# Two padding tensors removed and four small tensors placed elsewhere in SBUF

**Trace summary.** One profiled execution on the slowest core, in us unless ns is written; L12 is line 12 of the kernel. 1 busy time (PEld: TensorE's weight loads), 2 busy tenths in 40 slices (PEclk: granted clock), 3 DMA queues, 4 the chain that ended last, 5 costly groups with the idle time before them and its releaser, 6 DMA issues.

```text
span 2554.2 us, 33125 instructions
## 1 busy us (share of the span) xinstructions
PE 2515.3 (98%) x12268; PEld 2074.1 (81%) x12268; DVE 1343.9 (53%) x1955; ACT 750.1 (29%) x1032; POOL 371.1 (15%) x311
## 2 busy tenths in 40 slices
PE   8999999989999999999999999999999999999998
PEld 7888888765788888888888888888888778888887
DVE  7667656789487433554334443544217754433333
ACT  4112232368422221411111111322323642322223
POOL 2101023020120101311011011103001004111112
PEclk9999999999999999999999999999999999999999
DMA  6444435420344332232333322233332022332331
GB/s 200 148 135 148 138 114 130 97 71 18 99 130 134 99 99 91 91 108 91 99 99 99 99 83 66 66 99 94 91 104 75 17 66 83 99 99 85 98 93 70
DMA packets 372336, 250.38 MB, mean 98 GB/s; under 512 B 22864, under 2 KB 368528, under 8 KB 372240
## 3 DMA queue, kind: packets, MB, share of 16 engines
q1 hardware_dynamic: 372240, 249.10, 32.4%
HBM read 237.73 MB, written 2.10 MB: 94 GB/s over the span
## 4 chain that ended last, share of the span: by engine, by line
PE 90%; DVE 5%; ACT 2%; issue 1%; SPq 0%; DMA 0%; POOL 0%; DVEq 0%; ACTq 0%; POOLq 0%
PE PS L1003 24%; PE PS L1010 24%; PE PS L1005 24%; PE PS L978 3%; PE PS L979 3%; PE PS L981 3%; PE PS L1554 2%; PE PS L933 1%; PE PS L1546 1%; PE PS L1357 1%; DVE VA L1992 1%; PE PS L1190 1%; DVE WL L1971 1%; PE PS L1324 1%; PE PS L1507 0%
## 5 line engine op out<-in xcount | busy, mean ns | idle before, releaser
L1003 PE MATMUL PS<-NH,WH 128*128 128x512 f32 (+1 forms) x2112 | 615.4, 373 | 4.8 <-DVE WL L1971 2.4
L1005 PE MATMUL PS<-NH,WL 128*128 128x512 f32 (+1 forms) x2112 | 612.9, 371 | 0.0
L1010 PE MATMUL PS<-NL,WH 128*128 128x512 f32 (+1 forms) x2112 | 585.0, 372 | 0.0
L1971 DVE TENSOR_TENSOR WL<-RAW,WH 128x2048 fp32r<-128x2048 f32 (+1 forms) x187 | 466.8, 2496 | 104.7 <-ACT WH L1584 103.8
L1584 ACT ACTIVATE WH<-RAW 128x2048 fp32r<-128x2048 f32 (+1 forms) x187 | 355.7, 1902 | 488.7 <-PE PS L1010 481.2
L1010 PEld LDWEIGHTS PS<-NL,WH 128*128 128x128 f32 x2112 | 385.1, 188 | 71.3 <-POOL NL L2675 0.7
L1003 PEld LDWEIGHTS PS<-NH,WH 128*128 128x128 f32 x2112 | 381.9, 188 | 74.9 <-issue 7.0
L1005 PEld LDWEIGHTS PS<-NH,WL 128*128 128x128 f32 x2112 | 384.7, 188 | 70.7
L2633 POOL CAST HH<-VA 128x512 f32 (+2 forms) x88 | 60.9, 693 | 1292.9 <-DVE VA L2133 1292.9
L1658 ACT ACTIVATE SA<-PS 128x512 f32<-128x512 f32 x104 | 62.2, 598 | 627.3 <-PE PS L1010 596.5
L1003 PE MATMUL PS<-HH,WH 128*128 128x512 f32 (+1 forms) x820 | 235.5, 369 | 0.0
(11 more groups left out here) (357 smaller groups left out, 2545.0 us busy)
## 6 DMA issues: line engine op xcount, KB each, us to landing
RAW<-in_ffn_w_in SPq DMA_DIRECT2D x88, 512.0 KB, 4.6
MW<-in_w_mod SPq DMA_DIRECT2D x72, 512.0 KB, 3.4
RAW<-in_w_in SPq DMA_DIRECT2D x70, 512.0 KB, 4.0
RAW<-in_w_gate SPq DMA_DIRECT2D x44, 512.0 KB, 3.8
RAW<-in_w_up SPq DMA_DIRECT2D x44, 512.0 KB, 4.9
RAW<-in_w_down SPq DMA_DIRECT2D x32, 512.0 KB, 4.2
RAW<-in_ffn_w_out SPq DMA_DIRECT2D x32, 512.0 KB, 4.0
RAW<-in_w_out SPq DMA_DIRECT2D x16, 512.0 KB, 3.9
```

The costliest lines, as they stand in the source:

```text
L1003: pe.matmul(outs[half][x], w[half][0], xh(k), start=i == 0, stop=False)
L1005: pe.matmul(outs[half][x], w[half][1], xh(k), start=False, stop=False)
L1010: last = pe.matmul(outs[half][x], w[half][0], xl(k), start=False, stop=i == kn - 1)
L1971: dve.tensor_tensor(WL[1 - s][:, 0:cols], RAW[1 - s][:, 0:cols], WH[1 - s][:, 0:cols].bitcast(F32), ALU.subtract).then_inc(w_lo, 1)
```

**Timings so far.**

| | before |
|---|---|
| median of 3 runs | 2555.84 us (2555.73 to 2555.99) |
| the profiled execution's own time | 2555.99 us |
| its span | 2554.2 us |
| TensorE matmul busy | 2515.3 us (98%) |
| TensorE weight load busy | 2074.1 us (81%) |
| VectorE busy | 1343.9 us (53%) |
| ScalarE busy | 750.1 us (29%) |
| GpSimd busy | 371.1 us (15%) |
| share of the chain that ended last | PE 90%, DVE 5%, ACT 2% |

**Reference program.**

```python
def first_block(x, ...):
    for l in range(DEPTH):
        x = x + 0.5 * swiglu(rmsnorm(x, g_ffn1[l]), w1_gate[l], w1_up[l], w1_down[l])
        h = rmsnorm(x, g_mix[l])
        p = h @ w_in[l]
        qa, ka, va, qi, ki, wi, cq, ckv, kr = jnp.split(p, split_points, axis=-1)
        ...
        out_a = dsa_sparse_attention(qa, ka, va, qi, ki, wi)
        out_b = mla_attention(cq, ckv, kr, g_q_lat[l], g_kv_lat[l], w_uq[l], w_ukv[l], cos_b, sin_b)
        x = x + jnp.concatenate([out_a, out_b], axis=-1) @ w_out[l]
        x = x + 0.5 * swiglu(rmsnorm(x, g_ffn2[l]), w2_gate[l], w2_up[l], w2_down[l])
    return rmsnorm(x, g_final)

def second_block(x, c, ctx, c_ctx, ...):
    ...
        x = x + 0.5 * ml[2] * swiglu_2(modulate(rms_norm(x, norm1_g[layer]), ml[0], ml[1]), ...)
        cx = cx + 0.5 * mc[2] * swiglu_2(modulate(rms_norm(cx, norm1_g[layer]), mc[0], mc[1]), ...)
        ...
        y_conv_l = conv_branch(bg_l, cg_l, vc_l, conv_w[layer])
        o_l = latent_attention(q_l, k_all, v_all)
        x = x + ml[5] * merge_branches(y_conv_l, o_l, gt_l, ...)
        x = x + 0.5 * ml[8] * swiglu_2(modulate(rms_norm(x, norm3_g[layer]), ml[6], ml[7]), ...)
    return rms_norm(x, final_g)
```

**Patch.** HEAD and TAIL, two tensors that nothing reads or writes, are gone (128 and 64 bytes of each partition). GS and HG (160 and 96 bytes) are declared behind DEN instead of ahead of X. M8 and WI (32 and 256 bytes) are declared behind TB, ahead of the buffers of the index stage and PT, QB, KB and VB, instead of behind VB. All instructions are the same; their addresses differ.

```diff
-        GS, HG, HEAD = sb("GS", [P, 5, KD]), sb("HG", [P, 3, KD]), sb("HEAD", [P, 32])
         X = sb("X", [P, KD, T])
         xg = ExitStack()
         XG = sb("XG", [P, KD, T], F32, xg)
@@
         CV2 = sb("CV2", [P, KD, 2])
         MOD = sb("MOD", [P, NMOD * KD, 2])
         NM, DEN = sb("NM", [P, 4]), sb("DEN", [P, 4])
+        GS = sb("GS", [P, 5, KD])
+        HG = sb("HG", [P, 3, KD])
         RT = sb("RT", [P, 3 * NT])
         RF = sb("RF", [P, NT])
         QF, GX, eps2 = sb("QF", [P, KD]), sb("GX", [P, KD]), sb("eps2", [P, 1])
-        TAIL = sb("TAIL", [P, 16])
 
         ff = ExitStack()
         spare = ExitStack()
@@
         CM = sb("CM", [P, T], F32, a1)
         TB = sb("TB", [P, 2, T], F32, a1)
         PERM = NLF[:, 0:2, T:T + TC].rearrange("p a (b c) -> p a b c", b=2)
+        M8 = sb("M8", [P, 8], F32, a1)
+        WI = sb("WI", [P, NT, IDX_HEADS], F32, a1)
         early = ExitStack()
         QIH = sb("QIH", [P, 8, T - P], F32R, early)
         KIH, KIL = sb("KIH", [P, T], F32R, early), sb("KIL", [P, T], F32R, early)
@@
         PT = sb("PT", [P, NT * 8 * P], F32, a1)
         QB, KB = sb("QB", [P, 4, T], F32, a1), sb("KB", [P, 4, T], F32, a1)
         VB = sb("VB", [P, NT, HB, P], F32, a1)
-        M8, WI = sb("M8", [P, 8], F32, a1), sb("WI", [P, NT, IDX_HEADS], F32, a1)
         a1.close()
```

**Predicted.** The prediction took TensorE to bound the kernel nearly everywhere. Work counts summed to 0 us, and about 0.5 us was added for the risk in VectorE's index sums, giving 2556.3 us, range 2549 to 2566 us.

**Outcome.** New time over old: 1.0051, so slower.

With the change the kernel takes 2569.26 us (2568.82 to 2570.43), before it 2555.91 us. The ratio is 1.0051, with a 95% interval of 1.0037 to 1.0065: slower by about 13 us. The kernel before ran again beside each round of experiments and took 2557.47 us beside the first four and 2556.90 us beside the last two; their ratios are to these times, and the few executions of 2800 us and more, of either kernel, are left out of them.

What follows compares the result with a forecast made beforehand.

Steps and rivals of the forecast that it cites:

- no change as the likeliest case: Whole kernel: a time within 0.2% of before, chance 0.60; faster by over 0.2% had 0.15, slower by over 0.2% 0.25.
- TensorE bounds the kernel, and the change adds no wait, transfer or instruction: Whole kernel: TensorE busy 2515.3 of 2554.2 us; only starts inside a partition move, by count of work 0 us.
- as they vary today are not seen in TensorE's times: TensorE's main loops: rows of one shape reading different tensors agree within 2 ns, so the loops should keep their rate.
- the second comparison: TensorE's products with PT: 592 ns against V and 594 against VAP, taken as showing that starts do not matter.
- a term of 0 us: Whole kernel: by count of work the change sums to 0 us, and the main loops should keep their rate.
- the way to a slower time: TensorE's loops: new starts raise the 0.45 us step by 1%, some 20 us, to 2576 us; slower by over 0.2%: 0.25.
- the step of 0.45 us for two matmuls: Feed-forward stages: two 512-column matmuls take 0.45 us, above 0.427 at 2.4 GHz; placement could touch this small loss.
- the 0.5 us for the index sums: VectorE's 45 index sums with moved WI and VB: 5% more each would be 1.3 us; about 0.5 us added as risk.

**Why the prediction was wrong.**

The forecast was 2556.3 us, within 2549 to 2566, and no change as the likeliest case. Measured were 2569.26 us after 2555.91 before. Beside the runs with other placements told here the kernel before took 2557.5 or 2556.9 us. HH, YH, MH and NH are the high parts of activations, HL, YL, ML and NL their low parts; WH and WL hold the weights, high and low.

**The cause.** The loss of 13 us is TensorE's: with the changed placement, 512-column matmuls that follow one another with HH, HL, YH, YL, MH or ML moving start 233.3 ns apart in place of 226.7. 192 matmuls with MH and ML take 44.80 us in place of 43.52. What decides is the distance, modulo 256 bytes, between where the moving operand and the weights start in the partition: it was 0 and is now 192. Taking the 64-byte TAIL alone out of the kernel before brought the whole loss (2569.39 us). Putting it back into the changed kernel took the loss away (2557.89 us, not to be told from before). Moving activations and weights together by 64 bytes cost nothing (2557.92 us). Moving NH, NL and the weights by 64 bytes and leaving HH where it was slowed HH (2563.50 us). Moving HH and its kin 128 bytes away from the weights cost as much as the change (2571.85 us). Moving NH and NL alone away from the weights by 64 bytes slowed them instead and left HH as it was (2586.25 us).

**Right: TensorE bounds the kernel, and the change adds no wait, transfer or instruction.** Its busy time rose by 13.7 us (2515.3 to 2529.0), and so did the span (2554.2 to 2567.9), so each nanosecond per matmul came through in full.

**Wrong: that starts "as they vary today are not seen in TensorE's times".** The prediction compared 391 ns with NH, 391 with HH and 389 with MH moving, and took them for tensors at different places. They were at different places but with the same rest: in the kernel before, NH, NL, HH, HL, YH, YL, MH, ML, WH and WL all start at a multiple of 512 bytes. PT, V and VAP, the second comparison, do as well. Equal times of tensors with equal rests say nothing of other rests. Adding up the declared sizes between them, each rounded up to 32 bytes, would have shown that all their distances are multiples of 512, and that TAIL is what makes them so for HH and all behind it. So the sum put TensorE's step at no change, a term of 0 us, where the runs showed 12.3 us. The second comparison could not have warned of it either: after the change PT and VAP lie 32 bytes apart modulo 256, and their float32 matmuls of 512 columns still start 431 ns apart, as before; the products that lost are float32r.

**Right in kind, too small in chance: the way to a slower time.** The prediction named a dearer step of TensorE in the loops, 1% for 2576 us, and gave slower a chance of 0.25. The step rose by 2.9% (6.7 of 226.7 ns), but only for products with the HH, YH and MH family: their stretches account for 12.3 of the 13.8 us from the first to the last matmul. NH, with most of the matmuls, kept its distance from the weights and its 227 ns. The prediction also saw that the step of 0.45 us for two matmuls lies above 0.427 and took this as something that placement could touch; no run shows what that excess is made of, but the thought was the right one and got too little weight.

**Wrong: the 0.5 us for the index sums.** The prediction set this aside in case the moved buffers of the index stage cost VectorE time, in the one stretch in which TensorE is short of work. VectorE lost nothing (the tile WI after the change; minimum, median and maximum ns behind the count):

```profile
L2230 DVE SCALAR_TENSOR_TENSOR BIAS<-VB,WI,BIAS x27: 483/486/753, 465.6 to 509.3; 128x256 f32<-128x256 f32 x15, 128x512 f32<-128x512 f32 x6, 128x384 f32<-128x384 f32 x6
L2230 DVE SCALAR_TENSOR_TENSOR BIAS<-SA,WI,BIAS x18: 607/673/752, 520.1 to 542.5; 128x512 f32<-128x512 f32 x9, 128x384 f32<-128x384 f32 x9
```

The medians were 487 and 673 ns before and are 486 and 673, although BIAS, VB, WI and SA all start elsewhere. The reading of the stretch was off as well: the 27 sums out of VB run from 461 to 506 us, where TensorE is busy for 45.0 of 45 us, and only the 18 out of SA lie where it idles.

**The weights' read beside the moving operand's.** In the Trainium skill, the page "TensorE: Matmul & The Clock Gate", section "Step-by-step: what each phase is for", says that loading the next weights "doesn't steal SBUF read bandwidth from the running matmul", as two separate read ports serve them. The runs do not bear out that the two never touch each other: with the same instructions at the same clock, the distance between the two operands alone changed the step from 226.7 to 233.3 ns. By the formula for a single gap in the Trainium skill, page "TensorE: Matmul & The Clock Gate", section "Back-to-back issue gap", an estimate for 512 columns is 216 ns; here the steady step, with float32r operands and a weight load each time, is 226.7 ns at its shortest.

**What stays open.** That the two reads of TensorE collide on parts of SBUF picked by the address is the plain reading of these runs, and the equal 233 ns at steps with VectorE, ScalarE, GpSimd and the DMA engines all idle supports it; no run shows the mechanism itself. The slots that the DMAs fill (RAW) moved together with WH and WL in every run, so that it is the weights' place and not that of RAW rests on these idle steps. Nor did any run go into the best step itself, 544 cycles for 512 columns, of which a part may be placement too. Where matmuls of 512 and 256 columns alternate, as in the feed-forward stages with context tokens, the placement cost nothing: 384 matmuls with HH and HL took 66.77 us before and 66.57 after. Of the 13.8 us, 1.3 are not the distance but the clock: behind a wait of 3.6 us in the index stage TensorE was granted half its clock (0.50) in both kernels, and 10 of the next 12 matmuls with WH or WL moving stepped at 426 ns or more after the change, 3 of them before. Why the lower clock lasted longer stays open; with the 64-byte TAIL put back 0.9 of the 1.3 us was still there, and the run's time could not be told from before.

**What to carry to other kernels.**

Before saying that a change of placement is free, work out where the moving and the stationary operands start, and compare them modulo 256 bytes; this holds for float32r matmuls of 512 columns one behind the other, the only ones that lost here; a small tensor between two large ones can set this distance for all that lies behind it. Tensors with the same rest are no evidence for another rest. In this kernel, which TensorE bounds, keeping the distance at a multiple of 256 costs a few bytes of padding; it was worth 0.5% for HH and its kin, and 1.1% for NH and NL, the operands that are used most.

**What the runs showed of the hardware.**

- The steady step of a 512-column float32r matmul with a fresh weight load each time, by the distance of the moving operand from the weights, modulo 256: 0: 226.7 ns; 64: 229.0 ns; 128: 233.3 ns; 192: 233.3 ns (each over 192 matmuls with HH and HL in the last feed-forward stage). Modulo 512, a distance of 256 has 226.7 ns like 0, and 448 has 233.3 ns like 192. In such a stretch, at 192 the steps are 233 or 234 ns; at 64 they go 226, 229, 232 ns in turn; at 128 they alternate between 229 or 230 and 237 or 238 ns.
- The median step of 512-column float32 matmuls (PT by VAP, 23 steps) was 431 ns at a distance of 0 and 431 ns at 32, modulo 256.
- Where the granted clock was 0.50, behind 3.6 us in which TensorE was idle, 512-column matmuls stepped at 426 to 427 ns; where it was 1.00 the steady step was 226.7 ns at best.
- In the profiles, one of each run, DMA packets took more time when the weight slots did not start at a multiple of 512 bytes: 32.4% of the engines' span before, 33.5% in the change and with TAIL put back into it (slots 128 past), and 33.6% and 33.8% in the two runs with the slots 448 past; in the three runs with the slots where they were before 31.8% to 32.1%. It is not on the path that sets the end: the kernels with 33.5% (TAIL put back) and 33.8% (all moved by 64 bytes) are not to be told from before by their times.
